# Feed-forward part of a decoder layer: ScalarE's copy and scaling a step ahead of Gelu, one gate product moved, output products on two bank pairs, a weight ring of 11

### What is the reference?

```python
def reference(x, p, positions, w_in, ...):
        h = x @ w_in[i]                       # (8, 4096, 1024) @ (1024, 2560)
        u, z = gelu(u part of h), gelu(z part of h)
        attn = _dilated_attention(rope(q), rope(k), v)     # 8 heads, windows (128,1) (512,4) (2048,16)
        gm = u * (W_s (lower triangle, 128 x 128) @ LN(z) + b_s)
        mix = jnp.concatenate([attn, gm], axis=-1) @ w_o[i]
        x = _layernorm(ALPHA * x + mix, ln1_g[i], ln1_b[i])
        a = _causal_dwconv(x @ w_ff_a[i], conv_w[i], conv_b[i])     # 3 taps along the sequence
        ff = (jax.nn.gelu(a, approximate=False) * (x @ w_ff_b[i])) @ w_ff_down[i]     # D_FF = 2816
        x = _layernorm(ALPHA * x + ff, ln2_g[i], ln2_b[i])
        gate = jax.nn.sigmoid(x @ w_ple_gate[i] + b_ple_gate[i])
        ple = gate * (p[i] @ w_ple_in[i])
        x = _layernorm(ALPHA * x + ple, ln3_g[i], ln3_b[i])
    return x
```

### What was edited?

ScalarE: in step f the halo, the copy and the scaling of product a are done before Gelu of step f-1 and what stood beside that Gelu (squares, casts, tanh). TensorE: the first gate product of window w-1 stands ahead of the up products of window w instead of behind step 1; output products alternate between banks 4, 5 and 6, 7, and each waits for the addition two before it. The ring has 11 places instead of 9, the two new ones at 12 and 14 KB; with it KEPT goes from 7 to 9 and the chunks loaded a window from 81 to 79. VectorE's affines of the second norm and their transposes stand one step later, and the loads of the gate weights and two transposes in the down phase are issued at earlier chunks.

```diff
--- before.py
+++ after.py
@@ -23,7 +23,7 @@
 KB = 1024
 NT = 8
 NPT = 6
-NR = 9
+NR = 11
 NCHUNK = 84
 EARLY_TAPE = 44
 NW = 8
@@ -217,7 +217,7 @@
     wple = [sb("wple%d" % i, [128, D], BF16, 146 * KB + 2 * KB * i) for i in range(2)]
     gT = sb("gT", [128, NF, 512], BF16, 167 * KB)
     pT = sb("pT_sb", [128, 2, 512], BF16, 189 * KB)
-    ring = [sb("ring%d" % i, [128, D], BF16, 191 * KB + 2 * KB * i) for i in range(NR)]
+    ring = [sb("ring%d" % i, [128, D], BF16, ((191 if i < 9 else -6) + 2 * i) * KB) for i in range(NR)]
     xb = [sb("xb%d" % i, [128, D], BF16, 8 * KB + 2 * KB * i) for i in range(2)]
     junk = [sb("junk%d" % i, [128, D], BF16, (186, 209)[i] * KB) for i in range(2)]
     abuf = [sb("abuf%d" % i, [128, 520], F32, 211 * KB + 2080 * i) for i in range(2)]
@@ -381,9 +381,10 @@
     assert LQ[NHALF - 9] == len(LATE), LQ
 
 
-    GATE = (1, 4, 7, 10)
+    GATE = (0, 4, 7, 10)
     PLE = (3, 6, 9, 12)
     WO = (13, 14, 16, 17)
+    WO_BANK = (4, 6, 4, 6)
 
 
     KEPT = NR - 2
@@ -763,6 +764,9 @@
             else:
                 for tt in range(4):
                     transposed(pe, 0, w, tt)
+            if w:
+                pe.wait_ge(s_x2, 4 * (w - 1) + 1)
+                gate(w - 1, 0, 4)
             for f in range(NF):
                 up(w, f, 0)
                 up(w, f, 1)
@@ -774,21 +778,18 @@
                         else:
                             pe.wait_ge(s_x2, 4 * (w - 1) + 2)
                         ple(w - 1, tt, 6)
-                    if f in GATE:
+                    if f in GATE[1:]:
                         tt = GATE.index(f)
-                        if tt == 0:
-                            pe.wait_ge(s_x2, 4 * (w - 1) + 1)
-                        else:
-                            pe.wait_ge(s_gb, 4 * (w - 1) + tt)
+                        pe.wait_ge(s_gb, 4 * (w - 1) + tt)
                         gate(w - 1, tt, 4)
                 if w < NW - 1:
                     if f in WO:
                         tt = WO.index(f)
-                        if tt:
-                            pe.wait_ge(s_x1a, 4 * (w + 1) + tt)
+                        if tt >= 2:
+                            pe.wait_ge(s_x1a, 4 * (w + 1) + tt - 1)
                         elif w:
-                            pe.wait_ge(s_gb, 4 * w)
-                        wo(w + 1, tt, 4)
+                            pe.wait_ge(s_gm if tt else s_gb, 4 * w)
+                        wo(w + 1, tt, WO_BANK[tt])
             if w < NW - 1:
                 pe.wait_ge(s_x1a, 4 * (w + 2))
             if w:
@@ -974,6 +975,25 @@
         for tt in range(4):
             copy_T(0, tt, s_tr1, s_ct1, TRB[tt])
         saved = ac.n
+
+        def gelu(w, f):
+            n = NF * w + f
+            act.wait_ge(s_c2, n + 1)
+            act.activation(out=cacc[f % 2][:], in_=cacc[f % 2][:], func=AF.Gelu).then_inc(s_gl, 1)
+
+        def beside(w, f):
+
+            if w and f < 2:
+                squares(1, w - 1, 2 + f)
+            if w and f - 1 in PLE:
+                squares(2, w - 1, PLE.index(f - 1))
+            if w < NW - 1 and f - 1 in WO:
+                squares(0, w + 1, WO.index(f - 1))
+            if w and f in (3, 4):
+                cast_x(1, w - 1, f - 1)
+            if w < NW - 1 and f - 3 in WO:
+                cast_x(0, w + 1, WO.index(f - 3))
+
         for w in range(NW):
             for f in range(NF):
                 n = NF * w + f
@@ -990,20 +1010,13 @@
                                scale=cw[:, 2 * NF + f:2 * NF + f + 1], bias=cb[:, f:f + 1]).then_inc(s_cc, 1)
                 act.wait_ge(s_ab, n + 1)
                 saved = ac.up(act.copy(out=halo[:, f, :], in_=abuf[aj][:, 512:514]))
+                if f:
+                    gelu(w, f - 1)
+                    beside(w, f - 1)
                 if w and f - 1 in GATE:
                     tanh(w - 1, GATE.index(f - 1))
-                act.wait_ge(s_c2, n + 1)
-                act.activation(out=cacc[aj][:], in_=cacc[aj][:], func=AF.Gelu).then_inc(s_gl, 1)
-                if w and f < 2:
-                    squares(1, w - 1, 2 + f)
-                if w and f - 1 in PLE:
-                    squares(2, w - 1, PLE.index(f - 1))
-                if w < NW - 1 and f - 1 in WO:
-                    squares(0, w + 1, WO.index(f - 1))
-                if w and f in (2, 3):
-                    cast_x(1, w - 1, f)
-                if w < NW - 1 and f - 3 in WO:
-                    cast_x(0, w + 1, WO.index(f - 3))
+            gelu(w, NF - 1)
+            beside(w, NF - 1)
             squares(1, w, 0)
             squares(1, w, 1)
             if w < NW - 1:
@@ -1292,7 +1305,7 @@
                     if f - 1 in PLE:
                         gate_times(w - 1, PLE.index(f - 1), 6)
                 if w < NW - 1 and f - 1 in WO:
-                    add1(w + 1, WO.index(f - 1), 4)
+                    add1(w + 1, WO.index(f - 1), WO_BANK[WO.index(f - 1)])
                 dve.wait_ge(s_ab, n + 1)
                 dve.wait_ge(s_cc, n + 1)
                 k = ch.up(dve.scalar_tensor_tensor(out=cacc[aj][:], in0=abuf[aj][:, 1:513], scalar=cw[:, NF + f:NF + f + 1],
@@ -1301,9 +1314,9 @@
                 dve.scalar_tensor_tensor(out=cacc[aj][:], in0=abuf[aj][:, 0:512], scalar=cw[:, f:f + 1], in1=cacc[aj][:],
                                          op0=ALU.mult, op1=ALU.add).then_inc(s_c2, 1)
                 if w:
-                    if f == 1:
+                    if f == 2:
                         affine(1, w - 1, 2)
-                    if f == 2:
+                    if f == 3:
                         affine(1, w - 1, 3)
                     if f - 2 in PLE:
                         affine(2, w - 1, PLE.index(f - 2))
@@ -1692,8 +1705,8 @@
 
                 if w and f - 3 in PLE:
                     store(w - 1, PLE.index(f - 3))
-                if w and f in (3, 4):
-                    turn(1, w - 1, f - 1)
+                if w and f in (4, 5):
+                    turn(1, w - 1, f - 2)
                 if w < NW - 1 and f - 4 in WO:
                     turn(0, w + 1, WO.index(f - 4))
                 if 0 < w < NW - 1:
@@ -1708,12 +1721,12 @@
                     ring_load(m)
                     m += 1
 
-                if f % 4 == 2 and f < 32 and w < NW - 1:
-                    if f == 2:
+                if f % 3 == 1 and f < 24 and w < NW - 1:
+                    if f == 1:
                         sp.wait_ge(s_wo, 4 * (w + 2))
-                    load_wg(f // 4)
-                if f in (24, 28) and w < NW - 1:
-                    turn(1, w, (f - 24) // 4)
+                    load_wg(f // 3)
+                if f in (21, 25) and w < NW - 1:
+                    turn(1, w, (f - 21) // 4)
         for tt in range(4):
             store(NW - 1, tt)
         for tt in range(4):
```

### Where does the old version spend its time?

How to read it: one execution, slowest core, us unless ns; L and a number is a source line. 1 busy time by engine, 2 the same in 40 slices (tenths; PEclk the granted TensorE clock), 3 DMA queues, 4 the chain that set the end, 5 groups by cost and what they waited for, 6 DMA issues and landing times.

```text
span 1864.1 us, 35850 instructions; the slowest of 8 cores (1834.8 to 1864.1 us)
## 1 busy us (share of the span) xinstructions
PE 1688.0 (91%) x11208; PEld 790.8 (42%) x11208; DVE 1135.9 (61%) x1502; ACT 848.1 (45%) x1537; POOL 228.5 (12%) x477
## 2 busy tenths in 40 slices
PE   3997999877878899999999999999999999999993
PEld 1443444434554444444444444444444434444441
DVE  2873455646554566478288378468558738837736
ACT  3521335435876554355255255345445525525512
POOL 2432210000110101101001001101010100100001
PEclk9998999989788899999999999999999999999997
DMA  9697867576876446776967967877876786795551
GB/s 266 112 131 132 133 162 152 123 158 142 146 157 191 146 138 175 238 217 161 286 157 203 257 184 222 217 221 210 218 227 217 180 249 193 179 282 151 158 175 45
DMA packets 258085, 340.75 MB, mean 183 GB/s; under 512 B 111856, under 2 KB 139760, under 8 KB 256432
## 3 DMA queue, kind: packets, MB, share of 16 engines
q1 hardware_dynamic: 233808, 298.11, 55.4%
q0 software_dynamic: 11360, 33.00, 12.6%
q10 hardware_dynamic: 12736, 7.34, 1.4%
HBM read 325.63 MB, written 51.77 MB: 202 GB/s over the span
## 4 chain that ended last, share of the span: by engine, by line
PE 60%; DMA 12%; DVE 10%; issue 8%; ACT 6%; SPq 2%; POOL 1%; DVEq 0%; ACTq 0%; POOLq 0%
PE ps L731 23%; PE ps L742 12%; PE ps L705 5%; DMA tape<-wch 5%; PE ps L476 4%; PE ps L657 4%; DMA ring<-tape 3%; PE ps L560 2%; PE ps L472 2%; PE ps L580 2%; PE ps L621 2%; DVE cacc L1298 2%; PE ps L601 2%; DVE cacc L1301 1%; ACT abuf L986 1%
## 5 line engine op out<-in xcount | busy, mean ns | idle before, releaser
L731 PE MATMUL ps<-CC,ring 128*128 128x512 bf16 x2816 | 629.8, 381 | 19.6 <-DVE gT L1318 9.2
L731 PEld LDWEIGHTS ps<-CC,ring 128*128 128x128 bf16 x2816 | 274.7, 98 | 360.9 <-issue 37.7
L742 PE MATMUL ps<-ring,gT 128*128 128x512 bf16 x1408 | 310.7, 379 | 8.6 <-DMA ring<-tape 7.9
L996 ACT ACTIVATE cacc<-cacc 128x512 f32<-128x512 f32 x176 | 110.9, 630 | 312.5 <-DVE cacc L1301 312.5
L742 PEld LDWEIGHTS ps<-ring,gT 128*128 128x128 bf16 x1408 | 135.2, 98 | 181.6 <-issue 26.6
L1298 DVE SCALAR_TENSOR_TENSOR cacc<-abuf,cwb,cacc 128x512 f32<-128x512 f32 x176 | 131.9, 749 | 112.1 <-ACT cacc L989 111.9
L902 ACT ACTIVATE junk<-x,mvr 128x1024 bf16<-128x1024 f32 x96 | 109.6, 1141 | 197.8 <-POOL mvr L1431 197.8
L1318 DVE TENSOR_TENSOR gT<-cacc,ps 128x512 bf16<-128x512 f32 x176 | 120.5, 684 | 72.4 <-ACT cacc L996 64.7
L927 ACT ACTIVATE PT<-ps 128x1024 bf16<-128x1024 f32 (+1 forms) x124 | 122.5, 1012 | 72.0 <-PE ps L560 71.6
L986 ACT COPY abuf<-ps 128x512 f32<-128x512 f32 x176 | 101.8, 578 | 112.7 <-PE ps L731 112.7
L1244 DVE SCALAR_TENSOR_TENSOR x<-x,ps 128x1024 f32<-128x1024 f32 x32 | 37.8, 1219 | 182.7 <-PE ps L742 182.7
(11 more groups left out here) (140 smaller groups left out, 1884.7 us busy)
## 6 DMA issues: line engine op xcount, KB each, us to landing
ring<-tape SPq DMA_DIRECT2D x648, 256.0 KB, 3.9
wog<-tape SPq DMA_DIRECT2D x112, 256.0 KB, 5.7
tape<-wch POOLq DMA_DIRECT2D x84, 256.0 KB, 5.7
x<-x SPq DMA_DIRECT2D x32, 512.0 KB, 5.3
out<-x SPq DMA_DIRECT2D x32, 512.0 KB, 3.1
stage<-xT SPq DMA_DIRECT2D x14, 512.0 KB, 15.5
qkscr<-qst SPq DMA_DIRECT2D x40, 128.0 KB, 4.5
CC<-qkscr SPq DMA_DIRECT2D x8, 512.0 KB, 6.3
```

Source lines behind the costliest of these rows:

```text
L731: ins = pe.matmul(ps[:, 2 * half + f % 2, :], lhsT=ring[m % NR][:, 128 * kc:128 * (kc + 1)], rhs=CC[:, kc, 512 * w:512 * (w + 1)], start=( ...
L742: ins = pe.matmul(ps[:, down_bank(tt) + hf, :], lhsT=gT[:, f, 128 * tt:128 * (tt + 1)], rhs=ring[m % NR][:, 512 * hf:512 * (hf + 1)], star ...
```

### How fast was the old version?

| what | value |
|---|---|
| time, median of 3 runs (lowest, highest) | 1869.21 us (1867.01, 1898.74) |
| profiled execution: its own time / span of its slowest core (core 5) | 1865.69 / 1864.1 us |
| spans of the 8 cores | 1834.8 to 1864.1 us |
| busy: PE, DVE, ACT, POOL | 1688.0, 1135.9, 848.1, 228.5 us |
| PE busy in each 100 us from 700 to 1800 us | 96.0 to 98.7 us |
| granted TensorE clock there, by 100 us | 1.00 in ten of the eleven, 0.98 in one |
| share of the 16 DMA engines there | 0.56 to 0.79 |
| matmuls of up (L731): busy, number | 629.8 us, 2816 |
| matmuls of down (L742): busy, number | 310.7 us, 1408 |
| copy of product a by ScalarE (L986), mean | 578 ns |
| first tap by VectorE (L1298), mean | 749 ns |

### What was expected?

TensorE was taken to bound the seven windows, so only waits could be won back: 8.3 + 3 + 5.5 + 4.5 = 21 us off 1869 gave 1848 us, 1.1% faster, with 1834 to 1866 us as the range.

### Faster or slower?

Run time went up by 1.3%.

The changed kernel took 1895.16 us in the median (lowest 1891.55) against 1869.02 us on the same chip: a ratio of 1.0134, 95% interval 1.0096 to 1.0173. It is slower by 1.3%, where 1.1% faster was forecast. Ratios are taken from the runs in which no die ran at a lower clock, so they need not equal the quotients of the medians, which are of all runs.

The account below looks back on a forecast made before the run.

Parts of the forecast that it names:

- TensorE bounds the windows, so the change can only win back waits: Seven windows, about 700 to 1800 us: TensorE is busy 96 to 99 us of every 100, its products unchanged.
- The wait of 1.2 us at each window's head goes, 8.3 us: Window heads: a 3.6 us gate product replaces TensorE's wait for the addition emptying the down banks; all 8.3 us go.
- Waits ahead of output products 3 us less: Ahead of output products: the second bank pair removes 3 us of TensorE's 3.3 us of waits, leaving a remnant.
- for the ring 5.5 us less: Weight loads: two more ring places give each two chunks more lead, saving 5.5 of 7.9 us of waits.
- Of the 9.2 us for gT, 4.5 go: TensorE's waits for gT: taking Gelu's wait from before the copy saves 4.5 of 9.2 us; called the doubtful term.
- a bare step: Step of 16 TensorE matmuls, 3.5 us; gT lands about 2.9 us after the next product a, about 0.6 us slack.
- The loop of 3.5 us: Each step before the change: two taps, Gelu, next step's copy and scaling, 3.5 us without hand-overs, beside TensorE's 3.5 us.
- The rival: Later Gelu makes TensorE wait in most bare steps, near 1875 us; no own chance, slower by over 2% got 0.03.

### Why was the prediction wrong?

The change made the kernel 1.3% slower (ratio 1.0134), and the main cause is that three of its moves make TensorE wait 46.7 us more for the gated product gT (9.2 to 55.9 us), while all the waits it won back come to 17.8 us. The later Gelu is enough for nearly all of it: alone in the kernel before, it brought 43.5 us of these waits (9.2 to 52.7). The other two, left in without it, brought 27.5 (to 36.7). The shares overlap, so they depend on the order: put back one after another, the moves gave up 19.2 us (the later Gelu), 15.9 (the two affines a step later) and 11.5 (the gate product at the head); what remained gave 9.3, the value before. The times go the same way: 1.0134 with all, 1.0038 without the later Gelu, 0.9946 without the later affines too, 0.9925 with the gate product behind step 1 as well. The kernel before ran beside each of them; the last two were measured together, the others apart, and the ratio without the later Gelu (0.9993 to 1.0084) is not told from no change. From the start of the first up product to that of the last, mean of eight cores, it is clearer: 1131.8 us before; 1160.7 with all, 1143.0 without the later Gelu, 1125.3 without the later affines too, 1118.7 with the gate product back as well.

- *TensorE bounds the windows, so the change can only win back waits.* Right on the bound, wrong on "only": taking the sum over the waits that existed left no term for new ones. An engine that is idle for 39% of the span (VectorE, busy 61%) can still be late at a given moment.
- *The wait of 1.2 us at each window's head goes, 8.3 us.* It went. But the forecast took the gate product at the head as free filling. Behind step 1 that product (3.62 us) had given VectorE time in which to run its affines; at the head VectorE ends its additions during it and then idles 4.46 us until product a of step 0 is copied and scaled, against 2.37 with the gate product behind step 1. That costs 11.5 us, more than the 8.3 won.
- *Waits ahead of output products 3 us less, for the ring 5.5 us less.* Measured 3.3, and 6.2 on the slowest core (7.9 to 1.7). These are the sound part: with the bank pairs, the ring and the load order alone, the other three moves undone, the kernel took 1848.63 us against 1860.89, 0.7% faster.
- *Of the 9.2 us for gT, 4.5 go.* This is the step that failed: +46.7 instead of -4.5. The later Gelu was judged by a bare step (no gate or output product behind product b), where gT was to land 2.9 us after the next product a, 0.6 us before it is wanted. That reckoning held: in the trace gT of step 4 ended 3.0 us after product a of step 5, about 0.5 us before TensorE wanted it. What it left out is the engine behind it. With a gate or output product behind b, the next product a is 3.6 us further off, Gelu waits for it, and VectorE, whose gT product waits for Gelu, idles (183.0 us in all ahead of gT, 72.4 before) and then has gT, gate bias, taps, affine and the next gT to do in a row, 6.5 us in the trace. It is this next gT that TensorE waits for. Bare steps do nearly bear the later Gelu: with it late in the fourteen steps of a window that are bare, and in no others, it cost 3.7 us (40.4 against 36.7); the seven steps with a gate or output product behind b cost the other 15.5 of the 19.2.
- *The loop of 3.5 us* (taps, Gelu, copy, scaling) that the change opens was real but did not bind: TensorE waited for gT only 9 times before, and with ScalarE's old order, the gate product and the affines put back, the same 9 waits and 9.3 us remain.
- *The later affines* were in the diff and had no term in the sum. Undone together with the later Gelu they gave back 15.9 us more of waits than the Gelu's order alone (36.7 to 20.8).
- The range (1834 to 1866) rested on waits that could be seen. The rival (a later Gelu that makes TensorE wait in most bare steps, near 1875 us) had the direction, but the wrong steps and no part for the affines or the gate product.

The Trainium skill, "PSUM — Partial Sum Buffer", Engine vs sequencer instructions, says that the queues of ScalarE and VectorE are strict first in, first out. The traces agree: VectorE's gate bias, ready to run while gT waited for Gelu, started only after it, at 1266.33 behind the gT product of 1265.73, though the gate product that it reads had ended by 1261.9. The Trainium skill, "Perfetto Trace Analysis", Optimization Strategy, advises to find the gaps on the engine that binds and what blocks it. The gaps of the kernel before can be read just so in its trace, and 17.8 us of them were closed; the 46.7 us of new ones stand in the trace of the changed kernel alone.

What stays open: the kernel with only the bank pairs, the ring and the load order is 13.1 us shorter than the kernel before from the first to the last up product (1131.8 to 1118.7 us), while TensorE's waits from 640 us on fell by 8.9 us (37.5 to 28.6, means of eight cores); the down products are also 3.1 us less busy (310.7 to 307.6, slowest cores), and the remainder was not traced. No kernel had the later Gelu beside the two bank pairs with the affines and the gate product put back. What the later Gelu costs depends on its surroundings: alone in the kernel before, with one bank pair, it cost 4.9% (1951.2 us against 1863.71), as output products then also wait 36.1 us (3.3 before) for the addition that frees their banks.

### What carries over to other kernels?

When work is put a step later on an in-order engine, ask what stands between the two steps in the program of the engine it now waits for, and price the longest such step, not the bare one; then walk the engine behind it through that step, with all that queues up while it idles. Filling a wait of the binding engine with a product from elsewhere can take away the slack that the product gave at its old place (here 8.3 us won and 11.5 lost): count both ends. And a sum over existing waits says what can be won, not what can be lost, so every moved instruction of a diff needs a term, if only zero with its reason. When moves are undone one after another to price them, try the largest one alone as well: here the later Gelu cost 19.2 us of waits in one order and 43.5 in the other.

### What was not expected of the hardware?

Nothing in the clock: the granted clock of the slowest core was 0.963 before and 0.964 after, though TensorE had 38 us more of short waits ahead of the up products. The waits for gT agree to 1.3 us between eight cores in each kernel (54.9 to 56.2 in the changed one), while those for the ring range from 4.1 to 7.9 us in the kernel before: here the waits between engines are nearly fixed by the program order. Neither kind makes the spread of the spans (1834.8 to 1864.1 us): the first up product starts at 614.2 us on one core and at 637.1 on another, and the stretch from it to the last one differs by 7.6 us only (1128.2 to 1135.8). Most of the spread is there before the windows begin; its cause was not traced.
